# Reciprocal roots of four norms as one power operation on GpSimd, in a one-core hybrid decoder step

### What is the reference?

```python
def rms_norm(x, g):
    xf = x.astype(jnp.float32)
    y = xf * lax.rsqrt(jnp.mean(xf * xf, axis=-1, keepdims=True) + EPS)
    return (y * g.astype(jnp.float32)).astype(x.dtype)
...
    h = modulate(rms_norm(x, g_pre_mix), shift_m, scale_m)            # norm 1
    ...
    mix = (jax.nn.sigmoid(z_pool) * y_pool + jax.nn.sigmoid(z_att) * y_att) @ w_out
    x = x + gate_m * rms_norm(mix, g_post_mix)                        # norm 2
    h = modulate(rms_norm(x, g_pre_ffn), shift_f, scale_f)            # norm 3
    hu_ext = jnp.concatenate([conv_hist, h @ w_up], axis=1)
    ...
    ffn = (jax.nn.gelu(a, approximate=True) * b) @ w_down
    x = x + gate_f * rms_norm(ffn, g_post_ffn)                        # norm 4
```

### What was edited?

The square root on ScalarE, the reciprocal on VectorE and the three operations of the Newton step are left out. In their place GpSimd raises the mean to the power -0.5, elementwise, with a constant tile of exponents that it fills once; VectorE signals it by `mean_ready`, and it signals `rooted`, on which the readers of `nrm[:, 5]` wait as before. The two single-element square roots on ScalarE, which loaded its table for this function ahead of norms 2 and 4, go too.

```diff
+            def root(n):                                   # on GpSimd
+                c = slice(0, 5 if n == 1 else 4 + NB)
+                pool.wait_ge(mean_ready, n)
+                pool.tensor_tensor(nrm[:, 5, c], nrm[:, 0, c], nrm[:, 1, c], ALU.pow).then_inc(rooted, 1)
+
+            step(pool.memset(nrm[:, 1, :], -0.5))
+            root(1)
             for gi in range(4):
...
+            root(2)
+            root(3)
             pool.wait_ge(tail_stored, 32)
...
+            root(4)
...
-            def root(n):                                   # on ScalarE
-                c = slice(0, 5 if n == 1 else 4 + NB)
-                act.wait_ge(mean_ready, n)
-                act.activation(nrm[:, 1, c], nrm[:, 0, c], ACT.Sqrt).then_inc(std_ready, 1)
-
-            root(1)
...
-                if m == 7:
-                    act.activation(seed[:, 8:9], eps[:, :], ACT.Sqrt)
...
-            root(2)
...
-            root(3)
...
-                    if (m, part) == (7, 1):
-                        act.activation(seed[:, 9:10], eps[:, :], ACT.Sqrt)
...
-            root(4)
...
-            def inverse_root(n):                           # on VectorE; its calls become mean(n)
+            def mean(n):
...
                 dve.tensor_scalar(v, src, 1.0 / D, EPS, ALU.mult, ALU.add).then_inc(mean_ready, 1)
-                v = nrm[:, 0, c]
-                dve.wait_ge(std_ready, n)
-                mark(dve.reciprocal(r0, nrm[:, 1, c]))
-                mine()
-                mark(dve.scalar_tensor_tensor(h, v, -0.5, r0, ALU.mult, ALU.mult))
-                mine()
-                mark(dve.tensor_tensor(nrm[:, 4, c], h, r0, ALU.mult))
-                mine()
-                dve.scalar_tensor_tensor(r1, nrm[:, 4, c], 1.5, r0, ALU.add, ALU.mult).then_inc(rooted, 1)
```

More of the change, by code:

```diff
@@ L328, in program @@
             sem(x) for x in ("x_turned", "x_out", "xs_turned", "xs_out", "hist_turned", "hist_ready"))
-        squared, summed, mean_ready, std_ready, rooted, rs_ready = (
-            sem(x) for x in ("squared", "summed", "mean_ready", "std_ready", "rooted", "rs_ready"))
+        squared, summed, mean_ready, rooted, rs_ready = (
+            sem(x) for x in ("squared", "summed", "mean_ready", "rooted", "rs_ready"))
         xr_ready, gained, us_ready = sem("xr_ready"), sem("gained"), sem("us_ready")
@@ L1062, in _ @@
             dve.tensor_tensor_reduce(x_sq[0:NB, 0, :], xs_rows[0:NB, :], xs_rows[0:NB, :], 1.0, 0.0, ALU.mult, ALU.add, x_sum[0:NB, 4:5]).then_inc(x_summed, 1)
-            def inverse_root(n):
+            def mean(n):
                 c = slice(0, 5 if n == 1 else 4 + NB)
-                v, r0, h, r1 = nrm[:, 0, c], nrm[:, 2, c], nrm[:, 3, c], nrm[:, 5, c]
+                v = nrm[:, 0, c]
                 if n == 1:
@@ L1101, in modulated @@
                 mark(dve.tensor_scalar(xT[:, k, :], uT[:, k, 0:TP], a_m[:, k, PROMPT:MC], mod[:, k, PROMPT:MC], ALU.mult, ALU.add))
-            inverse_root(1)
+            mean(1)
             dve.wait_ge(vec_out, 1)
@@ L1401, in _ @@
                     modulation(MIDDLE + 0)
-            inverse_root(2)
+            mean(2)
             dve.wait_ge(rooted, 2)
@@ L1414, in _ @@
             modulation(MIDDLE + 2)
-            inverse_root(3)
+            mean(3)
             dve.wait_ge(rooted, 3)
@@ L1497, in _ @@
                 take_samples(("down", m), 8 + m, gg_f)
-            inverse_root(4)
+            mean(4)
             dve.wait_ge(rooted, 4)
```

### What did one profiled run look like?

One profiled execution on the slowest core, in us unless ns is written; L12 is line 12 of the kernel. 1 busy time (PEld: TensorE's weight loads), 2 busy tenths in 40 slices (PEclk: granted clock), 3 DMA queues, 4 the chain that ended last, 5 costly groups with the idle time before them and its releaser, 6 DMA issues.

```text
span 1024.0 us, 21045 instructions
## 1 busy us (share of the span) xinstructions
PE 1000.2 (98%) x8961; PEld 972.0 (95%) x8961; DVE 472.9 (46%) x846; ACT 387.4 (38%) x633; POOL 112.4 (11%) x175
## 2 busy tenths in 40 slices
PE   7999999999999999999999998999999999999996
PEld 6899999999999999998989998999999999999996
DVE  6633324322542253325856448566555565532233
ACT  5334423432343234432113346454454544322132
POOL 1000300040004000324913000000000000000000
PEclk9999999999999999999999999999999999999998
DMA  9966486757666777439995672666666666666412
GB/s 319 316 237 207 154 262 234 243 174 250 230 241 210 254 253 248 154 94 362 368 313 202 216 263 73 203 225 223 222 220 223 226 217 199 192 216 189 123 46 84
DMA packets 218410, 222.34 MB, mean 217 GB/s; under 512 B 6429, under 2 KB 173725, under 8 KB 217533
## 3 DMA queue, kind: packets, MB, share of 16 engines
q1 hardware_dynamic: 218233, 220.85, 64.4%
q10 hardware_dynamic: 84, 0.15, 0.0%
HBM read 213.56 MB, written 96.03 MB: 302 GB/s over the span
## 4 chain that ended last, share of the span: by engine, by line
PE 84%; POOL 4%; DVE 4%; SPq 3%; DMA 2%; issue 2%; ACT 1%; DVEq 0%; ACTq 0%; POOLq 0%
PE acc L1514 73%; POOL cached L702 3%; SPq L403 2%; PE psT L1723 2%; PE psT L1736 1%; PE acc L1605 1%; PE psT L1750 1%; PE psS L1706 1%; PE psS L1563 1%; DMA ada_first<-in_w_ada 1%; POOL tha L709 1%; DVE w_lo L1010 1%; PE psT L1595 1%; PE psS L1704 1%; DMA qB<-sample_qkv 1%
## 5 line engine op out<-in xcount | busy, mean ns | idle before, releaser
L1514 PE MATMUL acc<-act_hi,w_hi 128*128 128x260 f32 x1856 | 380.3, 286 | 1.9 <-DVE w_lo L1010 1.3
L1514 PE MATMUL acc<-act_hi,w_lo 128*128 128x260 f32 x1856 | 373.6, 283 | 0.0
L1514 PE MATMUL acc<-act_lo,w_hi 128*128 128x260 f32 x1856 | 373.0, 282 | 0.0
L1010 DVE TENSOR_TENSOR w_lo<-raw,w_hi 128x1024 fp32r<-128x1024 f32 (+1 forms) x148 | 185.1, 1252 | 319.3 <-ACT w_hi L728 318.9
L1514 PEld LDWEIGHTS acc<-act_hi,w_hi 128*128 128x128 f32 x1856 | 285.4, 188 | 8.8 <-issue 5.4
L1514 PEld LDWEIGHTS acc<-act_hi,w_lo 128*128 128x128 f32 x1856 | 285.8, 188 | 0.0
L1514 PEld LDWEIGHTS acc<-act_lo,w_hi 128*128 128x128 f32 x1856 | 285.6, 188 | 0.0
L728 ACT ACTIVATE w_hi<-raw 128x1024 fp32r<-128x1024 f32 (+1 forms) x148 | 154.7, 1047 | 142.5 <-PE acc L1514 133.4
L1514 PE MATMUL acc<-g_hi,w_hi 128*128 128x260 f32 x352 | 71.6, 284 | 0.0
L1514 PE MATMUL acc<-g_hi,w_lo 128*128 128x260 f32 x352 | 70.8, 282 | 0.0
L1514 PE MATMUL acc<-g_lo,w_hi 128*128 128x260 f32 x352 | 70.7, 282 | 0.0
(11 more groups left out here) (286 smaller groups left out, 989.5 us busy)
## 6 DMA issues: line engine op xcount, KB each, us to landing
out_k_sample<-in_cache_k_w SPq DMA_DIRECT2D x89, 368.0 KB
out_v_sample<-in_cache_v_w SPq DMA_DIRECT2D x89, 368.0 KB
raw<-in_w_in SPq DMA_DIRECT2D x60, 512.0 KB, 9.1
raw<-in_w_up SPq DMA_DIRECT2D x44, 512.0 KB, 5.5
ada_last<-in_w_ada SPq DMA_DIRECT2D x12, 1024.0 KB, 9.4
ada_first<-in_w_ada SPq DMA_DIRECT2D x16, 512.0 KB, 7.4
raw<-in_w_down SPq DMA_DIRECT2D x16, 512.0 KB, 4.8
out_k_sample<-in_cache_k_w SPq DMA_DIRECT2D x16, 511.0 KB
```

Source lines behind the costliest of these rows:

```text
L1010: dve.tensor_tensor(w_lo[PLACE[n]][:, 0:cols], raw[:, n % RAW, 0:cols], w_hi[PLACE[n]][:, 0:cols].bitcast(F32), ALU.subtract).then_inc(lo_ ...
L1514: ins_ = pe.matmul(acc[b][:, half, 0:HALF], w, x[:, t, half * HALF:(half + 1) * HALF], start=first and i == 0 and j == 0, stop=last and i ...
```

### What were the times without the change?

| what | value |
|---|---|
| time, median of 3 runs | 1026.33 us (1026.19 to 1027.43) |
| time of the profiled execution | 1025.8 us |
| its span | 1024.0 us |
| mean granted clock of TensorE | 0.994 of full speed |
| TensorE busy | 1000.2 us, 98% |
| VectorE busy | 472.9 us, 46% |
| ScalarE busy | 387.4 us, 38% |
| GpSimd busy | 112.4 us, 11% |
| DMA queue of the loads and stores | 64.4% of 16 engines' span |

### What did the forecast say?

Where the change acts, a serial chain (sums of squares, mean, reciprocal root, first row using it) was taken to set the end. At three norms, 3 x 2.14 - 3.7 = +2.7 us gave 1029.0 us, range 1025.5 to 1037.

### What happened to the run time?

The edit hardly moved the run time (+0.38%).

The kernel with the change takes 1030.33 us (median of 5 runs, 1029.61 to 1032.14), against 1026.33 us in 5 runs of the kernel before on the same chip: a ratio of 1.0038 with a 95% interval of 1.0023 to 1.0053, so 2.4 to 5.4 us slower. The profiled execution took 1029.74 us, its span is 1027.9 us and its mean granted clock 0.991.

The account below looks back on a forecast made before the run.

Parts of the forecast that it names:

- Norm 1 is off the chain: At norm 1 the kernel waits for a weight load landing at 38.04 us; a root several us longer costs little there.
- The old roots take 3.7 us on the chain, all of which goes: At norms 2, 3 and 4, mean to first use takes 1.15, 1.16 and 1.41 us, and all of it goes.
- A power and its hand-overs take 2.14 us: On GpSimd at norms 2, 3 and 4, each new root costs 2.14 us, 0.14 us of it for two hand-overs.
- The square-root table loads stand where ScalarE waits, and give nothing: The square-root table loads that go stand where ScalarE waits for TensorE anyway, so removing them gains nothing.

### Why was the prediction right, and where its sum fell short?

The prediction was 1029.0 us with a range of 1025.5 to 1037, slower being the likeliest; the kernel takes 1030.33 us, 4.0 us more than before (2.4 to 5.4).

The main cause is the power on GpSimd: at norms 2, 3 and 4 it stands alone on the serial chain and takes 2.27 to 2.29 us for 12 columns. From the mean to the first use of the root it is 2.38 to 2.40 us where the old way took 1.15, 1.16 and 1.41 us, 3.45 us more by the two traces. With TensorE kept busy in both kernels, so that its clock stays at full, what is left between them is 3.33 us in the roots of the traces and 3.35 us in the mean spans (first to last instruction) of 11 executions each. The median times of these two differ by less, 2.6 us, since the kernel before with the added work took 1.8 to 3.6 us beyond its span; why is open.

Point by point:

- *Norm 1 is off the chain.* Right. Its root was ready long before a weight load landed. With norm 1 alone changed the time was not told apart from before (1027.33 against 1026.06 us, ratio interval 0.9993 to 1.0022), and the first wait for a load ended at 38.03 us as before (38.04 us).
- *The old roots take 3.7 us on the chain, all of which goes.* Right in the main: the rest of the chain from norm 2 to norm 3 kept its length (6.44 us before, 6.45 after, from norm 2's first use to norm 3's mean). At norm 4 the 1.41 us hold a gap of 0.28 us between root and first use, which was 0.03 us with norm 1 alone changed and 0.41 us with work added for TensorE; what sets it is open, and the loss there is uncertain by as much.
- *A power and its hand-overs take 2.14 us.* This is the term that was sized too small. They take 2.39 us, of which the power is 2.28 us (taken as 2.0 us) and the hand-overs 0.11 us; three times the difference is 0.75 us. No run before showed the 2.0 us, for the trace before has no power, and its plain operations on 16 columns are no measure either: the row of 222 ns is a subtraction, and an addition of as many columns took 440 ns, by the line below. That 2.0 us came near is luck as far as the rows go.

```profile
L691 POOL TENSOR_TENSOR pw<-uT,hist_sum 128x16 f32<-128x16 f32 x4 | 1.8, 440 | 0.3
```

- *The square-root table loads stand where ScalarE waits, and give nothing.* The trace before bears it out: the loads ahead of norms 2 and 4 lie at 601.20 and 1001.84 us, 1.28 us each, and behind them ScalarE still waited 3.71 and 3.97 us for TensorE. They were not tried by themselves.
- *What the sum left out: TensorE's clock.* Between norms 2 and 3 and the next products TensorE has only small products, transposes and waits, and its granted clock falls to the lower level for some us, in the kernel before as well. In the profiled execution before that fell beside VectorE's work and cost nothing; with the old root there and only norm 1 or only norm 4 changed it cost 1.4 and 2.9 us of the chain, and in the trace of the change 2.14 us. With the change all five executions had a mean clock of 0.990 to 0.992; 36 executions of the kernel before had 0.993 in the mean, and the kernels with TensorE kept busy 0.994 to 0.995 in the mean. By mean spans the added work gave back 1028.64 - 1026.82 = 1.8 us in the change (1.6 us with the 1027.06 us of its other measurement) and 1024.36 - 1023.47 = 0.9 us in the kernel before. So some 0.8 us of the 4.0 may be the clock's. This is a difference of differences over two measurements, and the intervals of the times don't confirm it: 1.0038 (1.0023 to 1.0053) without and 1.0023 (1.0014 to 1.0032) with the added work overlap. The Trainium skill, page "TensorE: Matmul & The Clock Gate", section "What's actually happening", has the clock set by how busy the engine has been of late; the traces agree in part. The clock stayed at 1.00 from 606 to 626 us once TensorE's waits there were filled; but in the trace before it was at 0.50 from 609.1 to 612.5 us while the records have TensorE busy without a gap, with sums of single columns and small products ahead, so the recorded busy time alone doesn't tell when it falls.
- *The lead of 1.7 us in the trace of the change.* Two waits for loads ended earlier there. It isn't the change's: the first load landed as early (36.98 us, against 36.87 us with the change and 38.04 us before) in the kernel that keeps all four old roots and only has work added for TensorE at norms 2 and 3, and as late as before (38.03 us) with norm 1 alone changed. What sets it is open. One trace of each kernel would have put it down as a gain.

The 3.35 us and the 0.8 us add up to about the 4.0 us measured, but they come from the same mean spans, so that this is no check; a check of the roots' part is only the 3.33 us that the rows give.

### What carries over to other kernels?

Before a short serial step is moved to another engine, price the new operation itself at its width: one operation in the place of five gains nothing if it takes 2.28 us against about 1.15 us for all five with their hand-overs. On an idle engine too, an operation is cheap in a serial stage only if its own duration is short, since nothing there hides it. And where TensorE waits between such steps, look at the granted clock on both sides and over several executions, for a slow stretch in one trace can lie on the chain or beside it.

### What did the runs show of the hardware that was not expected?

A power on GpSimd gets longer with its width: 1177 ns for 5 columns and 2276 ns for 12. If it grows evenly between these two widths, which no third one shows, that is 157 ns a column and about 0.39 us beside. Plain operations there took 1037 ns for an addition of 511 columns and 1393 ns for a subtraction of 512, 2.0 and 2.7 ns a column, so a power's column costs some sixty to eighty of theirs. The Trainium skill, page "GPSIMD Engine Reference", section "3.1 Elementwise — side-by-side cycle accounting", has 4497 ns for an addition of 2048 elements, by division an estimate of 2.2 ns a column; this case's trace agrees for the plain operations. By the rows of the power, an estimate, it would match the old root of 1.15 us at four columns: 4 x 0.157 + 0.39 + 0.11 = 1.13 us. At 12 columns its duration was the same (2.27 us) 9 us after the power before it and some 400 us after.
